# Output projection, first layer norm and first two query tiles by token half; output weights in gather buffers; query tiles 2 to 7 between value products

## What was changed

- The output projection, its residual add, the layer norm and query tiles 0 and 1 with their key scores run for the first token half, then for the second. Products are then 128 columns wide instead of 256.
- The four output weight tiles no longer pass through the ring. ScalarE's queue loads them into gather buffers 0, 1, 2 and 6, and the gathers use the buffers in the order 3, 4, 5, 7, 0, 1, 2, 6; the first gather into one of those four waits for the second half's product with that tile. The ring goes on with the query tiles.
- Experts of head 0 are picked after the first half; then VectorE does the second half's residual adds between the picks of head 1.
- Query tiles 2 to 7 run on TensorE behind slots 3, 5, 7, 9, 11 and 13, with their scores one slot later; the second half of query tiles 0 and 1 runs behind slot 1.

```diff
 STREAM = [("q", 1, 4), ("k", 1, 4), ("v", 1, 4), ("xbc", 1, 12), ("z", 1, 8), ("g", 1, 8),
-          ("attn", 1, 4), ("ssd", 2, 4), ("out", 1, 4), ("query", 1, 8),
+          ("attn", 1, 4), ("ssd", 2, 4), ("query", 1, 8), ("out", 1, 4),
...
-ALL_BUFFERS, FEWER_BUFFERS, FEWER_FROM = (0, 1, 2, 3, 4, 5, 6, 7), (0, 1, 2, 4, 5, 6, 7), 200
+ALL_BUFFERS, FEWER_BUFFERS, FEWER_FROM = (3, 4, 5, 7, 0, 1, 2, 6), (0, 1, 2, 4, 5, 6, 7), 200
...
-VALUES_BESIDE = [range(0), range(0), range(0), range(0, 2), range(2, 6), range(6, 10), range(10, 14), range(14, 18)]
+QUERY_AT = {3: 2, 5: 3, 7: 4, 9: 5, 11: 6, 13: 7}
+OUT_TILES = 4
+OUT_HOMES = (0, 1, 2, 6)
...
         @block.tensor
...
+            def out_tile(u, t):
+
+                pe.wait_ge(S("y_taken"), out_count(u, t) - 2)
...
+            def out_and_mean(u):
+
+                for t in range(u, 3):
+                    out_tile(u, t)
+                o = open_bank(pe, ("m1", u))
+                mean_chunks(u, o, range(0, 4))
+                out_tile(u, 3)
+                made(mean_chunks(u, o, range(4, 8)), ("m1", u))
...
+            out_and_mean(0)
+            variance(0)
+            out_tile(1, 0)
+            half_query(0, 0)
+            hidden_rows(0)
+            hidden_rows(1)
+            half_scores(0, 0)
+            half_query(1, 0)
+            half_scores(1, 0)
+            out_and_mean(1)
+            variance(1)
...
-            for t in range(8):
-                project("query", t, H, ready=None if t else h_from(1))
...
-                for n in VALUES_BESIDE[t]:
-                    weigh_value(n)
-            key_scores(7)
...
-            for n in range(VALUES_BESIDE[7][-1] + 1, SLOTS_ALL):
+            for n in range(SLOTS_ALL):
                 if n in TENSOR_TURN:
                     weigh_value(n)
+                if n == 1:
+                    half_query(0, 1)
+                    half_query(1, 1)
+                    half_scores(0, 1)
+                    half_scores(1, 1)
+                    hidden_rows(2)
+                    hidden_rows(3)
+                if n in QUERY_AT:
+                    project("query", QUERY_AT[n], H)
+                if n - 1 in QUERY_AT:
+                    key_scores(QUERY_AT[n - 1])
...
+                if not LAP[n] and b in OUT_HOMES:
+
+                    pool.wait_ge(S("y_made"), out_count(1, OUT_HOMES.index(b)))
...
         @block.scalar
...
+            act.wait_ge(S("y_made"), SSD_HEADS // 2)
+            for t in range(4):
+                act.dma_start(out_weights(t), io["stream"][TILE0["query"] + t]).then_inc(S("out_landed"), 16)
...
-            for n in range(VALUES_BESIDE[7][-1] + 1, SLOTS_ALL):
+            for n in range(SLOTS_ALL):
                 gelu(n)
                 weight(n)
+                if n == 0:
+                    norm_root(1)
+                if n == 1:
+                    gained(1)
+                if n == 2:
+                    half_query_out(0, 1)
+                    half_query_out(1, 1)
...
+            for t in range(4):
+                out_taken(0, t)
+            center(0)
+            normed_chunks(0)
...
             pick_keys(0)
             pick_pairs(0)
             pick_experts(0)
-            for i in range(4):
-                wait_taken(dve, ("h2", i))
-            dve.wait_ge(S("x_scaled"), 1 + DC)
+            out_taken(1, 0)
+            pick_keys(1)
+            out_taken(1, 1)
+            pick_pairs(1)
+            out_taken(1, 2)
+            pick_experts(1)
+            out_taken(1, 3)
+            center(1)
...
             for n in range(SLOTS_ALL):
                 j, k = n // TOPK, n % TOPK
                 dot(n)
...
-                if n in (1, 3, 5):
-                    (pick_keys, pick_pairs, pick_experts)[(1, 3, 5).index(n)](1)
+                if n == 0:
+                    normed_chunks(1)
```

More of the change, by code:

```diff
@@ L57 @@
 TILE0, COLT0 = {}, {}
+SPLIT = 2
 def _number_tiles():
@@ L62, in _number_tiles @@
     for name, groups, cols in STREAM:
-        TILE0[name], COLT0[name] = tile, colt
+        halved = SPLIT if name == "query" else 0
+        TILE0[name], COLT0[name] = tile, colt - halved
         tile += groups * cols
-        colt += 0 if name == "uk_uv" else cols
+        colt += 0 if name in ("uk_uv", "out") else cols - halved
     return tile
 _number_tiles()
-FRONT = TILE0["rec_in"]
+FRONT = TILE0["out"]
 def plan_entries():
@@ L170, in plan_jobs @@
     jobs += [("gn", g) for g in range(GROUPS)]
-    jobs += ["mean1", "var1"]
-    jobs += [("sc", 0), ("sc", 1)] + [("h2", i) for i in range(4)]
-    jobs += [("sc", c) for c in range(2, 16)]
+    jobs += [("m1", 0), ("v1", 0), ("qh", 0, 0), ("h2", 0), ("h2", 1), ("sh", 0, 0), ("qh", 1, 0), ("sh", 1, 0)]
+    jobs += [("m1", 1), ("v1", 1), ("qh", 0, 1), ("qh", 1, 1), ("sh", 0, 1), ("sh", 1, 1), ("h2", 2), ("h2", 3)]
+    jobs += [("sc", c) for c in range(4, 16)]
     jobs += [("mean", 0), ("var", 0), ("mix0", 0)] + [("rg", 0, c) for c in range(4)] + [("mlp0", 0), ("mix1", 0)]
@@ L261, in program @@
         rows = PROJ[:, 69:71, :].rearrange("p a b -> p (a b)")[:, 0:NROW]
-        RS = AUX[:, 31, :]
         PS = ctx.enter_context(nc.psum_tensor("PS", [P, 8, 512], F32))
@@ L415, in program, with out_bank, out_count, out_weights @@
         gflat = GT.rearrange("p t h k -> p t (h k)")
+        def out_bank(u, t):
+            return PS[:, 2 + t % 2, 0:256]
+        def out_count(u, t):
+            return SSD_HEADS // 2 + 4 * u + t + 1
+        def out_weights(t):
+            return UV[OUT_HOMES[t]]
         def slot_done(e, n):
@@ L590, in _ @@
             shift_tile(3)
-            with sp.Fori(1, FRONT // SLOTS) as i:
+            with sp.Fori(1, TILE0["query"] // SLOTS) as i:
                 for s in range(SLOTS):
@@ L595, in _ @@
                                  .rearrange("o p n -> p (o n)")).then_inc(S(f"tile_landed{s}"), 16)
+            for t in range(TILE0["query"], FRONT):
+                s = t % SLOTS
+                sp.wait_ge(S(f"tile_used{s}"), t // SLOTS)
+                sp.dma_start(ring[:, s, :], io["stream"][t + OUT_TILES]).then_inc(S(f"tile_landed{s}"), 16)
             for e, (name, i, u) in enumerate(ENTRIES):
@@ L828, in _ @@
                 project("ssd", t, YS, 2, ready=None if t else lambda k: pe.wait_ge(S("ys_ready"), k + 1))
-            def add_chunks(o, chunks):
-                ready = taken_from("out")
+            def out_tile(u, t):
+                pe.wait_ge(S("y_taken"), out_count(u, t) - 2)
+                o, w = out_bank(u, t), out_weights(t).rearrange("p (k n) -> p k n", k=DC)
+                if u == 0 and t == 0:
+                    pe.wait_ge(S("out_landed"), 64)
+                ready = taken_from("ssd") if u == 0 and t == 0 else None
+                for c in range(2):
+                    for k in range(DC):
+                        if ready and c == 0:
+                            ready(k)
+                        mm = pe.matmul(o[:, c * P:(c + 1) * P], w[:, k, c * P:(c + 1) * P], MIX[:, k, us(u)],
+                                       start=(k == 0), stop=(k == DC - 1))
+                mm.then_inc(S("y_made"), 1)
@@ L832, in add_chunks, with mean_chunks @@
+            def mean_chunks(u, o, chunks):
                 for k in chunks:
-                    ready(k)
-                    mm = pe.matmul(o[:, 0:TOK], ones, X[:, k, :], start=(k == 0), stop=(k == DC - 1), skip_group_check=True)
-                return mm
[L837 to L842, removed]
@@ L843, in _ @@
-            sum_chunks("var1", PROJ[:, 48:56, :], DC, ready=lambda k: pe.wait_ge(S("ln_square"), k + 1))
+                    pe.wait_ge(S("y_taken"), out_count(u, k // 2))
+                    mm = pe.matmul(o[:, 0:P], ones, X[:, k, us(u)], start=(k == 0), stop=(k == DC - 1), skip_group_check=True)
+                return mm
+            def out_and_mean(u):
[5 more added lines that the diff above has]
+                made(mean_chunks(u, o, range(4, 8)), ("m1", u))
@@ new lines, in variance, with half_query @@
+            def variance(u):
+                sum_chunks(("v1", u), PROJ[:, 48:56, us(u)], DC, width=P,
+                           ready=lambda k: pe.wait_ge(S("ln_square"), 2 * u + k // 4 + 1))
+            def half_query(t, u):
+                o = open_bank(pe, ("qh", t, u))
+                w = tile_wait("query", t)
+                for c in range(2):
+                    for k in range(DC):
+                        if t == 0 and c == 0:
+                            pe.wait_ge(S("h_ready"), DC + DC * u + k + 1)
+                        mm = pe.matmul(o[:, c * P:(c + 1) * P], w[:, k, c * P:(c + 1) * P], H[:, k, us(u)],
+                                       start=(k == 0), stop=(k == DC - 1))
+                made(mm, ("qh", t, u))
@@ new lines, in half_scores @@
+            def half_scores(t, u):
+                o = open_bank(pe, ("sh", t, u))
+                if t == 0 and u == 0:
+                    pe.wait_ge(S("sk_landed"), 16)
```

(143 more changed lines are left out.)

## What the kernel has to compute

```python
def first_block(...):
    ...
    mixed = (g_attn * y_attn + g_ssd * y_ssd) @ w_out[l]          # "out": 1024 x 1024, 4 weight tiles
    x = layer_norm(ALPHA * x + gate1 * mixed, ln1_g[l], ln1_b[l])
    h2 = x * (1.0 + scale2) + shift2
    y_ffn = peer_ffn(h2, peer_w_query[l], peer_sub_keys[l], peer_u[l], peer_v[l])
    x = layer_norm(ALPHA * x + gate2 * y_ffn, ln2_g[l], ln2_b[l])
    return x

def peer_ffn(h, w_query, sub_keys, expert_u, expert_v):           # 8 heads, 16 experts of 16384 a head
    ...
    def one_block(tb):
        q = (tb @ w_query).reshape(-1, PEER_HEADS, 2, PEER_HALF_DIM)      # "query": 8 weight tiles, one a head
        sc = jnp.einsum('thjd,jkd->thjk', q, sub_keys)
        val, idx = lax.top_k(sc, PEER_TOPK)
        cand_s = val[:, :, 0, :, None] + val[:, :, 1, None, :]
        ...
        top_s, pos = lax.top_k(cand_s, PEER_TOPK)
        eidx = jnp.take_along_axis(cand_i, pos, axis=-1)
        g = jax.nn.softmax(top_s, axis=-1)
        act = jax.nn.gelu(jnp.einsum('thkd,td->thk', expert_u[eidx], tb), approximate=False)
        return jnp.einsum('thk,thkd->td', g * act, expert_v[eidx])
```

## The kernel as it stood

| | |
|---|---|
| time, median of 3 runs | 1864.23 us (1862.0 to 1864.29) |
| profiled execution: own time | 1869.4 us |
| profiled execution: span of the trace | 1867.8 us |
| TensorE matmul busy | 1679.7 us (90%) |
| VectorE busy | 914.8 us (49%) |
| ScalarE busy | 564.5 us (30%) |
| DMA moved | 563.15 MB, mean 302 GB/s |
| mean granted TensorE clock | 0.968 |

### Profiler output for the unedited kernel

The page is one execution under the profiler, slowest core; times in us unless marked ns, Lnnn a source line. Parts: engine busy times, 40 slices in busy tenths (PEclk is TensorE's granted clock), DMA queues, the critical chain, the costliest instruction groups (busy, mean ns, idle before and its releaser), DMA issues.

```text
span 1867.8 us, 30539 instructions
## 1 busy us (share of the span) xinstructions
PE 1679.7 (90%) x12330; PEld 1582.9 (85%) x12330; DVE 914.8 (49%) x2278; ACT 564.5 (30%) x1521; POOL 327.7 (18%) x301
## 2 busy tenths in 40 slices
PE   4999999999999878778897899877699999999998
PEld 4788878888789777778897898876699999989998
DVE  5642375651256677766877855459634210321200
ACT  0111224840143444434565321225513100132100
POOL 0100000000023444435323321226300000020000
PEclk9998999999999999989899999989899999999999
DMA  8963348334379999999999999999867988645884
GB/s 362 375 232 111 113 127 258 113 135 154 119 289 402 398 420 421 421 419 420 399 414 410 421 420 421 421 387 389 336 266 250 325 294 297 251 167 205 272 294 132
DMA packets 85434, 563.15 MB, mean 302 GB/s; under 512 B 8832, under 2 KB 17568, under 8 KB 17968
## 3 DMA queue, kind: packets, MB, share of 16 engines
q0 software_dynamic: 39776, 289.46, 37.9%
q1 hardware_dynamic: 38992, 256.05, 37.1%
q10 hardware_dynamic: 6528, 15.72, 2.9%
HBM read 556.96 MB, written 4.23 MB: 300 GB/s over the span
## 4 chain that ended last, share of the span: by engine, by line
PE 68%; DMA 18%; DVE 6%; ACT 4%; issue 3%; POOL 0%; SPq 0%; ACTq 0%; DVEq 0%
PE PS L899 30%; PE PS L636 21%; PE PS L862 8%; DMA AUX<-in_peer_uv_dram,SCR 6%; DMA ring<-in_stream_dram 6%; DMA V<-in_peer_uv_dram,SCR 4%; DMA CONV<-in_peer_uv_dram,SCR 2%; PE PS L707 1%; DVE PROJ L2086 1%; PE PS L658 1%; PE PS L682 1%; PE PS L756 1%; ACT PROJ L1425 1%; ACT L1410 1%; PE PS L1013 0%
## 5 line engine op out<-in xcount | busy, mean ns | idle before, releaser
L636 PE MATMUL PS<-H,ring 128*128 128x256 f32 x1280 | 289.6, 388 | 7.9 <-DMA ring<-in_stream_dram 4.3
L636 PEld LDWEIGHTS PS<-H,ring 128*128 128x128 f32 x1280 | 247.2, 195 | 44.5 <-issue 9.9
L862 PE MATMUL PS<-PROJ,AUX 128*128 128x128 f32 x1632 | 209.0, 288 | 64.2 <-ACT PROJ L1425 64.0
L899 PE MATMUL PS<-H,ring 128*128 128x128 f32 x2272 | 261.1, 276 | 4.0 <-DMA ring<-in_stream_dram 2.3
L899 PEld LDWEIGHTS PS<-H,ring 128*128 128x128 f32 x2272 | 257.4, 192 | 5.2 <-issue 4.3
L862 PEld LDWEIGHTS PS<-PROJ,AUX 128*128 128x128 f32 x1632 | 199.2, 202 | 72.3 <-ACT PROJ L1425 72.1
L1221 POOL DMA_INDIRECT AUX<-in_peer_uv_dram,SCR x124 | 146.0, 1177 | 442.3 <-DVE SCR L2070 198.9
L862 PE MATMUL PS<-PROJ,CONV 128*128 128x128 f32 x1328 | 172.9, 292 | 49.8 <-ACT PROJ L1425 49.8
L862 PEld LDWEIGHTS PS<-PROJ,CONV 128*128 128x128 f32 x1328 | 166.2, 207 | 54.8 <-ACT PROJ L1425 54.5
L899 PE MATMUL PS<-PROJ,ring 128*128 128x128 f32 x1664 | 193.7, 277 | 9.4 <-DMA ring<-in_stream_dram 9.4
L899 PEld LDWEIGHTS PS<-PROJ,ring 128*128 128x128 f32 x1664 | 190.1, 193 | 11.7 <-DMA ring<-in_stream_dram 9.6
(11 more groups left out here) (339 smaller groups left out, 1878.5 us busy)
## 6 DMA issues: line engine op xcount, KB each, us to landing
ring<-in_stream_dram SPq DMA_DIRECT2D x185, 1024.0 KB, 5.2
AUX<-in_stream_dram SPq DMA_DIRECT2D x51, 1024.0 KB, 4.9
AUX<-in_ada_dram POOLq DMA_DIRECT2D x16, 1024.0 KB, 9.6
PROJ<-in_ada_dram ACTq DMA_DIRECT2D x4, 1024.0 KB, 20.2
AUX<-in_ada_dram SPq DMA_DIRECT2D x4, 1024.0 KB, 20.0
bias_skewed<-AUX ACTq DMA_DIRECT2D x1, 3072.0 KB, 39.9
ring<-in_stream_dram ACTq DMA_DIRECT2D x2, 1024.0 KB, 26.9
PROJ<-in_rgw_dram ACTq DMA_DIRECT2D x2, 1024.0 KB, 10.8
```

The source lines that it names most:

```text
L636: mm = pe.matmul(acc(n, c), w[:, k, c * P:(c + 1) * P], src[:, g * DC + k, :], start=(g == 0 and k == 0 and (c == 0 or groups == 1)), stop ...
L862: mm = pe.matmul(y_chunk(t, c), UV[b][:, D + c * P:D + (c + 1) * P], DIAG[turn % ND], start=(k == 0 and c % 4 == 0), stop=(k == SPT - 1), ...
L899: mm = pe.matmul(acc2(u, n)[:, c * P:(c + 1) * P], w[:, k, c * P:(c + 1) * P], src, start=(g == 0 and k == 0 and (c == 0 or groups == 1)), ...
```

## Measured

The edit cost 0.90% of the run time.

| | before | after |
|---|---|---|
| time, median of 4 runs | 1863.12 us | 1881.10 us |
| range | 1858.58 to 1864.29 us | 1880.56 to 1883.78 us |
| profiled execution: own time | 1869.4 us | 1880.99 us |
| profiled execution: span | 1867.8 us | 1879.2 us |
| DMA moved | 563.15 MB | 563.19 MB |

The change made the kernel slower: ratio 1.0090, 95% interval 1.0070 to 1.0111, which is 17 us (the two medians are 18 us apart). The two traces differ by only 11.4 us in span. The profiled execution of before took 1869.4 us, 6 us above its median; that of after lay at its median. So the traces show the shape of some 11 us of the loss, and the timed runs its size.

A forecast was written before the change was run, and what follows sets the result against it. The prediction took DMA to bound the kernel from the first gather on. Despite gathers starting some 21 us earlier, 5 units would be missing at saturation, adding 12 us to the time before: 1875 us, range 1858 to 1886.

The forecast's parts named there:

- The expert stretch runs on DMA, and what counts is the bytes moved when it is saturated again: From 620 to 900 us DMA is saturated at 420 GB/s; 1 MB units moved by its start decide, about 2.5 us each.
- The first gather comes some 21 us earlier, near 509: Opening: half-wide products and norm start queries near 492 and picks near 499, so the first gather falls some 21 us earlier.
- A query tile, its scores and two slots take 11.4 us of TensorE and ask for three loads of 1 MB, 7.5 us of DMA, so a third of DMA is unused: Query tiles 2 to 7: a third of DMA bandwidth unused over six tiles, 68 us, with slot 14 near 618.
- TensorE waits in the opening, so that slot 3 comes near 550 us: Before the tile pairs, TensorE waits for the second half's adds, root and gains; slot 3 near 550 us.
- 12 us for the 5 missing units: Around 620 us: some 30 units landed against 34 and one more ring tile before; 5 missing cost 12 us, never regained.
- The strongest way to the other side: half of the early start survives, 1854 us: Opening: TensorE's new waits much smaller, slots pass queries early, half the earlier start survives: 1854 us; faster by over 0.2%: 0.17.

## Looking back

### Why the prediction was right, and which terms were off

The forecast was slower, 1875 us (1858 to 1886), with 5 units of 1 MB missing when DMA is saturated again; measured were 1881.1 us. **The main cause is the placing of query tiles 2 to 7 two slots apart on TensorE**, which frees the gather buffers too slowly to keep DMA busy: with these tiles eight slots apart and all else of the change kept, the kernel took 1865.9 us, level with the kernel before (ratio 0.9992, against 1.0090). It is not the only cost: the opening, with the second half's query work and TensorE's waits, takes about half as much again in bytes, at any spacing. That part is paid out of the earlier start. The bytes show both (MB moved, summed from the traces):

| kernel | by 530 us | 530 to 560 | 560 to 640 | by 640 us |
|---|---|---|---|---|
| before | 99.2 | 12.2 | 31.7 | 143.1 |
| the change, tiles two slots apart | 107.3 | 7.9 | 24.0 | 139.2 |
| the change, tiles four slots apart | 105.4 | 8.5 | 27.2 | 141.1 |
| the change, tiles eight slots apart | 105.5 | 8.5 | 31.6 | 145.6 |
| before, two slots with a tile | 99.4 | 12.4 | 30.2 | 142.0 |

Against the kernel before, the change leads by 8.1 MB at 530 us. It loses 4.3 MB of that up to 560 us, in the opening, and 7.7 MB more up to 640 us, beside the query tiles. Only the second part answers to the spacing: with the tiles eight apart it is 0.1 MB.

- *The expert stretch runs on DMA, and what counts is the bytes moved when it is saturated again.* Held. From 640 to 900 us both kernels moved 420 GB/s. The change had 3.9 MB less behind it at 640 us and 4.0 MB less at 900, and its gathers lagged by 8.5 us on average (6.8 to 10.7) from slot 40 to slot 192, no less at the end than at the start. The Trainium skill, page "Perfetto Trace Analysis", section "Engine Utilization" (under "Roofline"), says that a core alone on its pair is bounded by its 16 DMA engines at about 435 GB/s in sum; by that rule hardly anything could be caught up, and the traces agree: from 500 us to the last gather no stretch of 10 us or more, in any of the kernels, went over 431 GB/s. A small lag did not stay in every trace, though: in the kernel before with two slots a tile, 3 us of it had built up at slot 40 and was gone by the last slots.
- *The first gather comes some 21 us earlier, near 509.* Held: 505.1 instead of 530.3, 25 us.
- *A query tile, its scores and two slots take 11.4 us of TensorE and ask for three loads of 1 MB, 7.5 us of DMA, so a third of DMA is unused.* Held: the chain shows 11.4 us a cycle, with DMA at 249 to 288 GB/s from 560 to 609 us, about two thirds of 420. Slot 14, the last of this stretch, ends at 611.6 us (put at 618). In the kernel before, two slots a tile instead of four cost 4 to 5 us (ratio 1.0027), with one short exponential more on ScalarE as the only other difference.
- *TensorE waits in the opening, so that slot 3 comes near 550 us.* Held in sign, not priced as a term of its own; slot 3 ended at 545.3 us. The opening took 4.3 MB of the lead, 10 us of DMA. From 480 to 530 us TensorE was busy 38.70 us after against 44.54 before. It then stood idle for 4.28 us before slot 1's product and was granted the lower of its clock's two levels (1.2 of 2.4 GHz) from 526.4 to 533.2 us, in which that product took 3.78 us, where slot 0's had taken 2.05. Behind it came 10 us of the second half's query work without a slot. Moving that work two slots later gained nothing (1885.2 us, ratio 1.0095). With tiles four slots apart, as before the change, the new kernel still took 1875.9 us (ratio 1.0052), with TensorE busy 76.11 of 78 us from 560 to 638: with six tiles still to come, TensorE goes on limiting. With the tiles eight apart DMA limits, at 0.98 from 560 to 620 us.
- *12 us for the 5 missing units.* The units were too many and other terms too few, so that 1875 us came as near as it did partly because the two errors ran against each other. Missing at 640 us were 3.9 MB, 3.7 units, 9 us. What I had not priced: the change of the buffer order. At slot 200 the old order of seven asks for a buffer freed only by slot 196, where before the change slot 192 had freed it, and no gather starts for 27 us. It is small, since weight tiles use the DMA in that time: with the seven buffers in the order in which they come free the change took 1879.9 us (ratio 1.0079, interval 1.0052 to 1.0106, which holds the 1.0090 of the change as it is). Together with the last slots the lag grew from 8.8 us at slot 192 to 12.3 at the last gather. The rest of the 17 us is in no trace: the profiled execution of before took 6 us more than its median.
- *The strongest way to the other side: half of the early start survives, 1854 us.* It did not, with any of the placings. Of 25 us, 7 were left at slot 12 and none at slot 16; with the tiles eight slots apart 7.7 were left at slot 40. Eight buffers hold 8 MB, about 20 us of DMA; after that, gathers go at the pace at which TensorE frees buffers, however early the first one was. With tiles eight apart and the seven buffers in the order in which they come free, the time was 1860.7 us, 4 us under before (ratio 0.9977).

What stays open: the part that each of the opening, the buffer order and the tail has in the 10 us that the four-slot placing leaves, of which its trace shows only 4; and why the last gathers lose the lead of about 5.5 us that the fastest variant (tiles eight apart, the seven buffers in the order in which they come free) had up to slot 248. In its stretch from 1300 to 1340 us DMA is at 0.92 (0.95 in the kernel before) and the chain runs in good part through ScalarE's exponentials and their table loads, as it does in the kernel before; that these absorb the lead was argued, not tried.

### What to carry to other kernels

In a stretch that DMA limits, an earlier first load is worth only what the buffers hold; from then on what counts is how fast buffers are freed. When other work of the freeing engine is put between the slots, compare the time of one cycle with the DMA time of what that cycle sets free (here 11.4 us for 7.5 us of DMA), and spread the work until the second is the larger one (here eight slots a tile: some 22 us for 22.5 us of DMA). When a ring of buffers changes its order, look also at the places far away where the order is taken up again.

### What the runs showed of the hardware that was not expected

One core held 420 GB/s over hundreds of microseconds (640 to 900 us), with gathers of 1 MB by row index and plain 1 MB weight tiles mixed. ScalarE pays 1.28 us for each table load, and an instruction can start right behind it (load from 518.85 to 520.13 us, gelu at 520.14). The second half's norm root, set between two gelus, brings two such loads, at 521.18 and 522.86 us, right behind the one at 518.85. Of the two, the first stands in TensorE's way: VectorE waited 2.95 us for the root, then normed and took slot 1's dot product, and only then came slot 1's gelu and its product at 527.55 us. The second had ended at 524.14, and ScalarE waited 2.33 us more for the dot product.

```profile
521.18 1.28 ACT L1467 ACT_TABLE_LOAD   x1
522.48 0.37 ACT L1467 ACTIVATE SCR<-PS,small 128x128 f32<-128x128 f32 x1
522.86 1.28 ACT L1503 ACT_TABLE_LOAD   x1
522.88 0.95 DVE L2121 RECIPROCAL SCR<-SCR 128x128 f32<-128x128 f32 x1 [2.95 <-ACT SCR L1467]
526.48 0.20 ACT L1503 ACTIVATE small<-small 128x1 f32<-128x1 f32 x1 [2.33 <-DVE small L2203]
```
